# A decoder layer on eight cores: second layer norm from sums of z and of its squares, last projection in two column halves

### Which function is being tuned?

```python
r = alpha * h + peer_ffn(h, w_q, sub_keys, u_tab, v_tab)
ple = sigmoid(r @ w_ple_gate + b_ple_gate) * (p @ w_ple_proj)
x = layer_norm(r + ple, ln2_g, ln2_b)

def layer_norm(x, g, b):
    mu = mean(x)
    var = mean((x - mu) ** 2)
    return (x - mu) * rsqrt(var + 1e-5) * g + b
```

### Which lines change?

The weight w_ple_proj is stored as two column halves of two row blocks and loaded in four pieces of 256 KB instead of two of 512 KB; a row of a piece is 512 elements (2 KB) on each partition, before 1024 (4 KB). The projection runs as two halves into banks 2 and 6. For each half VectorE multiplies, then adds r with a sum; ScalarE squares each half with a sum. The mean and the mean of squares are matmuls that accumulate over the halves, and the variance is had as the mean of squares less the square of the mean, through the bias of the root. Centring is merged with the multiplication by the gain.

```diff
-    put("w_ple_proj", [P, KP, D], o)
+    put("w_ple_proj", [P, HALVES * KP, Q * HC], o)      # HALVES = 2, HC = 128
...
-            for k in range(KP):
+            for k in range(HALVES * KP):
                 pool.dma_start(m["w_ple_proj"][:, k], io["w_ple_proj"][:, k]).then_inc(loaded["w_ple_proj"][k], 16)
...
-            quartered(2, 0, DQ, lambda k: pT[:, k, :], "w_ple_proj").then_inc(s["proj_full"], 1)
-
-            nc.tensor.matmul(ps[0][:, 0:1], m["avg"][:], r_sum, start=True, stop=False)
-            pe.wait_ge(s["mean2_part"], 1)
-            nc.tensor.matmul(ps[0][:, 0:1], m["avg"][:], sums[:, 1:2], start=False, stop=True).then_inc(s["mean2_full"], 1)
-            pe.wait_ge(s["var2_part"], 1)
-            nc.tensor.matmul(ps[0][:, 2:3], m["avg"][:], squares[:, 1:2], start=True, stop=True).then_inc(s["var2_full"], 1)
+            for i in range(HALVES):
+                for k in range(KP):
+                    arrived(pe, "w_ple_proj", i * KP + k)
+                    for c in range(Q):
+                        last = nc.tensor.matmul(tile(PROJ_BANKS[i], c, 0, HC), pT[:, k, :],
+                                                m["w_ple_proj"][:, i * KP + k, c * HC:(c + 1) * HC],
+                                                start=(k == 0), stop=(k == KP - 1))
+                last.then_inc(s["proj_full"], 1)
+            for i in range(HALVES):
+                pe.wait_ge(s["mean2_part"], i + 1)
+                last = nc.tensor.matmul(ps[0][:, 0:1], m["avg"][:], sums2[:, i:i + 1], start=(i == 0), stop=(i == HALVES - 1))
+            last.then_inc(s["mean2_full"], 1)
+            for i in range(HALVES):
+                pe.wait_ge(s["var2_part"], i + 1)
+                last = nc.tensor.matmul(ps[3][:, 0:1], m["avg"][:], squares2[:, i:i + 1], start=(i == 0), stop=(i == HALVES - 1))
+            last.then_inc(s["var2_full"], 1)
...
-            spread(1, m["z2"][:], s["centred2"], s["var2_part"], s["var2_full"], s["std2_ready"])
+            nc.scalar.activation(warm[:, 0:1], ident[:, 0:1], ACT.Sqrt)
+            for i in range(HALVES):
+                half = slice(i * HC, (i + 1) * HC)
+                act.wait_ge(s["mean2_part"], i + 1)
+                nc.scalar.activation(m["squared"][:, half], m["z2"][:, half], ACT.Square,
+                                     accum_out=squares2[:, i:i + 1]).then_inc(s["var2_part"], 1)
+            act.wait_ge(s["bias2_ready"], 1)
+            act.wait_ge(s["var2_full"], 1)
+            nc.scalar.activation(root[:, 1:2], ps[3][:, 0:1], ACT.Sqrt, bias=var_bias).then_inc(s["std2_ready"], 1)
...
             nc.vector.scalar_tensor_tensor(out=m["r"][:], in0=m["h"][:], scalar=ALPHA, in1=ps[7][:, 0:DQ],
-                                           op0=ALU.mult, op1=ALU.add, accum_out=r_sum).then_inc(s["r_ready"], 1)
+                                           op0=ALU.mult, op1=ALU.add).then_inc(s["r_ready"], 1)
...
-            dve.wait_ge(s["proj_full"], 1)
             dve.wait_ge(s["ple_sig"], 1)
-            nc.vector.scalar_tensor_tensor(out=m["z2"][:], in0=m["ple"][:], scalar=1.0, in1=ps[2][:, 0:DQ], op0=ALU.mult,
-                                           op1=ALU.mult, accum_out=sums[:, 1:2]).then_inc(s["mean2_part"], 1)
+            dve.wait_ge(s["r_ready"], 1)
+            for i in range(HALVES):
+                half = slice(i * HC, (i + 1) * HC)
+                dve.wait_ge(s["proj_full"], i + 1)
+                dv.done(nc.vector.tensor_tensor(m["z2"][:, half], m["ple"][:, half], ps[PROJ_BANKS[i]][:, 0:HC], ALU.mult))
+                dv.wait(dve)
+                nc.vector.scalar_tensor_tensor(out=m["z2"][:, half], in0=m["z2"][:, half], scalar=1.0, in1=m["r"][:, half],
+                                               op0=ALU.mult, op1=ALU.add, accum_out=sums2[:, i:i + 1]).then_inc(s["mean2_part"], 1)
             dve.wait_ge(s["mean2_full"], 1)
-            nc.vector.scalar_tensor_tensor(out=m["z2"][:], in0=m["z2"][:], scalar=ps[0][:, 0:1], in1=m["r"][:],
-                                           op0=ALU.subtract, op1=ALU.add).then_inc(s["centred2"], 1)
-            dve.wait_ge(s["centred2"], 1)
-            scale_and_shift(1, m["z2"][:], R_LN2, s["std2_ready"], m["y_out"][:], s["out_ready"])
+            dv.done(nc.vector.tensor_scalar(mean_neg, ps[0][:, 0:1], -1.0, None, ALU.mult))
+            dv.wait(dve)
+            nc.vector.scalar_tensor_tensor(out=var_bias, in0=ps[0][:, 0:1], scalar=mean_neg, in1=ln_eps, op0=ALU.mult,
+                                           op1=ALU.add).then_inc(s["bias2_ready"], 1)
+            dve.wait_ge(s["mean2_part"], HALVES)
+            dv.done(nc.vector.scalar_tensor_tensor(out=m["y_out"][:], in0=m["z2"][:], scalar=ps[0][:, 0:1], in1=rows[:, R_LN2, :],
+                                                   op0=ALU.subtract, op1=ALU.mult))
+            dve.wait_ge(s["std2_ready"], 1)
+            dv.done(nc.vector.reciprocal(root[:, 1:2], root[:, 1:2]))
+            dv.wait(dve)
+            nc.vector.scalar_tensor_tensor(out=m["y_out"][:], in0=m["y_out"][:], scalar=root[:, 1:2], in1=rows[:, R_LN2 + 1, :],
+                                           op0=ALU.mult, op1=ALU.add).then_inc(s["out_ready"], 1)
...
+    ple_proj = tall(i["w_ple_proj"][0]).reshape(P, KP, Q, HALVES, HC).transpose(0, 3, 1, 2, 4)
...
-        "w_ple_proj": tall(i["w_ple_proj"][0]),
+        "w_ple_proj": ple_proj.reshape(P, HALVES * KP, Q * HC),
```

More of the change, by code:

```diff
@@ L51 @@
 WE = 4
+HALVES = 2
+HC = DQ // HALVES
+PROJ_BANKS = (2, 6)
 ROUTE_BANKS = ((4, 5, 6), (0, 1, 3))
@@ L208 @@
           "w_gate0": 1, "w_gate1": 1, "w_br": 2, "w_out": 4, "subk": 1, "pwq0": 4, "pwq1": 4, "w_ple_gate": KD,
-          "w_ple_proj": KP}
+          "w_ple_proj": HALVES * KP}
 SIGNALS = (
@@ L217 @@
     "qm_split sig_ready probs_ready probsT_ready yT_ready mergedT_ready hT_ready hrep_ready pq_ready pqT_ready "
-    "ckv_root cq_root std_ready std2_ready centred centred2 gate_exp gelu_ready ple_sig rT_even rT_odd "
+    "ckv_root cq_root std_ready std2_ready centred bias2_ready gate_exp gelu_ready ple_sig rT_even rT_odd "
     "zeroed consts_made ckv_ready k_roped q_roped ckvT_ready cqT_ready qm_roped nmax_ready gate_biased y_ready merged_ready "
@@ L249, in program @@
     sums, squares, root = (small[:, 32 + 2 * i:34 + 2 * i] for i in range(3))
-    r_sum = small[:, 38:39]
+    sums2, squares2, mean_neg, var_bias = small[:, 74:76], small[:, 76:78], small[:, 78:79], small[:, 79:80]
     nbest, total, inverse = small[:, 64:66], small[:, 66:68], small[:, 68:70]
```

### What does the profiler show before the change?

One profiled execution on the slowest core, in us unless ns is written; L12 is line 12 of the kernel. 1 busy time (PEld: TensorE's weight loads), 2 busy tenths in 40 slices (PEclk: granted clock), 3 DMA queues, 4 the chain that ended last, 5 costly groups with the idle time before them and its releaser, 6 DMA issues.

```text
span 248.3 us, 2998 instructions; the slowest of 8 cores (246.0 to 248.3 us)
## 1 busy us (share of the span) xinstructions
PE 148.0 (60%) x1235; PEld 66.0 (27%) x1235; DVE 81.8 (33%) x246; ACT 41.1 (17%) x109; POOL 41.0 (17%) x45
## 2 busy tenths in 40 slices
PE   1999999999987964565570063322333343335762
PEld 1753448447444521322130010000000000000312
DVE  1003004000112210206619864444444444447103
ACT  2033014003226430101040300000000000002131
POOL 0000000000000000000272074223343434720000
PEclk9997989989889997599655555555555555555595
DMA  6999999999999999999999999999999999999930
GB/s 172 254 334 335 330 343 356 360 338 333 335 318 340 334 335 350 347 344 343 318 341 332 350 340 343 322 301 335 356 325 335 358 342 339 335 323 341 306 140 21
DMA packets 11396, 78.87 MB, mean 318 GB/s; under 512 B 1268, under 2 KB 1396, under 8 KB 4340
## 3 DMA queue, kind: packets, MB, share of 16 engines
q1 hardware_dynamic: 5480, 41.47, 50.1%
q0 software_dynamic: 5904, 37.23, 44.4%
HBM read 78.56 MB, written 0.13 MB: 317 GB/s over the span
## 4 chain that ended last, share of the span: by engine, by line
DMA 49%; PE 32%; DVE 6%; POOL 3%; issue 3%; SPq 2%; ACT 2%; POOLq 0%; DVEq 0%
DMA uv<-uv_dram,expert 22%; DMA pwq<-pwq_dram 13%; PE bank L349 13%; DMA w_ple_proj<-w_ple_proj_dram 9%; PE bank L362 8%; DMA w_ckv<-w_ckv_dram 4%; SPq L282 2%; POOL uv L314 2%; PE bank L547 2%; PE bank L367 2%; PE bank L438 2%; PE bank L383 1%; PE bank L430 1%; DVE uv L859 1%; POOL w_ple_gate L337 1%
## 5 line engine op out<-in xcount | busy, mean ns | idle before, releaser
L547 PE MATMUL bank<-uv,w_diag 128*32 128x256 f32 x256 | 34.6, 634 | 66.3 <-DVE w_diag L851 66.0
L314 POOL DMA_INDIRECT uv<-uv_dram,expert x30 | 32.3, 1077 | 173.7 <-DVE expert L825 122.0
L859 DVE SCALAR_TENSOR_TENSOR uv<-uv,h_rep 128x1024 f32<-128x1024 f32 x32 | 39.2, 1228 | 42.9 <-DMA uv<-uv_dram,expert 42.6
L547 PEld LDWEIGHTS bank<-uv,w_diag 128*32 128x32 f32 x256 | 6.5, 140 | 94.5 <-DVE w_diag L851 93.3
L666 ACT ACTIVATE act_gelu<-act 128x1 f32<-128x1 f32 x32 | 6.5, 204 | 81.5 <-DVE uv L859 81.5
L349 PE MATMUL bank<-w_k,xT 128*128 128x512 f32 x32 | 16.4, 678 | 0.0
L362 PE MATMUL bank<-pwq,hT 128*32 128x256 f32 x128 | 10.9, 483 | 7.7 <-DMA pwq<-pwq_dram 7.7
L349 PE MATMUL bank<-w_v,xT 128*128 128x512 f32 x32 | 15.0, 632 | 0.0
L377 PE MATMUL bank<-w_ckv,xT 128*128 128x288 f32 x32 | 10.9, 507 | 5.5 <-DMA w_ckv<-w_ckv_dram 5.5
L377 PEld LDWEIGHTS bank<-w_ckv,xT 128*128 128x128 f32 x32 | 7.6, 244 | 8.3 <-issue 5.9
L851 DVE TENSOR_SCALAR w_diag<-consts,act_gelu,gates 128x32 f32<-128x32 f32 x32 | 9.5, 297 | 0.1
(11 more groups left out here) (205 smaller groups left out, 157.6 us busy)
## 6 DMA issues: line engine op xcount, KB each, us to landing
w_gate<-w_gate_dram SPq DMA_DIRECT2D x2, 4096.0 KB, 37.8
pwq<-pwq_dram SPq DMA_DIRECT2D x8, 1024.0 KB, 26.0
w_br<-w_br_dram SPq DMA_DIRECT2D x2, 2048.0 KB, 23.5
w_out<-w_out_dram SPq DMA_DIRECT2D x4, 1024.0 KB, 19.5
w_ple_gate<-w_ple_gate_dram POOLq DMA_DIRECT2D x5, 512.0 KB, 20.3
w_k<-w_k_dram SPq DMA_DIRECT2D x2, 1024.0 KB, 11.6
w_q<-w_q_dram SPq DMA_DIRECT2D x1, 2048.0 KB, 17.3
w_cq<-w_cq_dram SPq DMA_DIRECT2D x1, 2048.0 KB, 23.1
```

The lines of the kernel that those rows point to most:

```text
L314: pool.indirect_dma_start(out=dst, out_offset=None, in_=table, in_offset=bass.IndirectOffsetOnAxis(ap=index, axis=0)).then_inc(arrived, 16)
L547: last = nc.tensor.matmul(tile(7, c, 0, DQ), m["w_diag"][:, g % WE, :], m[f"uv{g % SLOTS}"][:, D + c * DQ:D + (c + 1) * DQ], start=(g == 0 ...
L859: nc.vector.scalar_tensor_tensor(out=u, in0=u, scalar=1.0, in1=m["h_rep"][:], op0=ALU.mult, op1=ALU.mult, accum_out=m["act"][:, g:g + 1]). ...
```

### How long did it take before?

| what | value |
|---|---|
| median time of 3 runs | 249.98 us |
| profiled execution, its own time | 250.77 us |
| its span, slowest core (core 5) | 248.3 us |
| spans of the 8 cores | 246.0 to 248.3 us |
| busy on core 5: TensorE / VectorE / ScalarE | 148.0 / 81.8 / 41.1 us |
| DMA, mean over the span | 318 GB/s |
| share of the chain that ended last: DMA / TensorE / VectorE | 49% / 32% / 6% |
| first loads (0 to 12 us): packets, MB | 1230, 2.51 |

### What did the forecast say?

The prediction took the end as bound by a load, then a serial chain. The chain, 4.52 us cut to 3.3 to 3.7, gains 0.8 to 1.2; the load costs 0.1 to 0.4; likeliest net 0.8: 249.2 us, range 248.4 to 250.5.

### Did it help?

Run time stayed within half a per cent, down by 0.46%.

The kernel became faster: 249.13 us median (248.47 to 249.54, 10 runs) against 250.15 us before (249.94 to 250.99, 10 runs) in the same series, ratio 0.9954, 95% interval 0.994 to 0.9967. By the ratio that is 0.46%, or 1.15 us of 250.15; the two medians differ by 1.02 us. The profiled execution took 249.02 us; its slowest core is core 3 with a span of 246.9 us (before: core 5, 248.3 us).

What follows compares the result with a forecast made beforehand.

Steps and rivals of the forecast that it cites:

- Direction and place: Last few microseconds: everything ahead of the last weight piece's landing unchanged, chain behind it shorter; faster by over 0.2%, chance 0.64.
- The time: Whole kernel: net gain of 0.8 us likeliest, giving 249.2 us, range 248.4 to 250.5.
- The sum of the new chain: From the last projection matmuls to the last vector instruction: 3.3 to 3.7 us instead of 4.52.
- the queue on TensorE: Ahead of the variance matmul: matmuls of the mean and first half add up to 0.4 us.
- The 0.6: Behind the squares at the kernel's end: the variance matmul takes 0.6 us.
- the path that I counted: Behind the last piece: projection, product, sum, squares, variance matmul, root, reciprocal, scaling; 3.3 to 3.7 us with gaps.
- Small terms: Behind the last piece: half a projection 0.45 us, product of 128 columns 0.29, sum with accumulator 0.37.
- The load: End of the projection weight's load: rows of 2 KB make the last piece land 0.1 to 0.4 us later.
- my term: Last weight load: a 2 KB row costs half of a 4 KB row's 156 ns plus a little; 0.1 to 0.4 us.
- the rival: Last weight load: 2 KB rows cost 137 ns, 4.4 us instead of 2.5, time near 250.9; slower by over 0.2%: 0.15.

### Why was the prediction right, and which terms were off?

**The main cause.** The kernel is faster because the serial chain behind the last piece of the last weight is about a microsecond shorter: 4.09 us before and 3.07 us after on cores whose TensorE kept 2.4 GHz, 4.52 and 3.08 on the slowest core of each. The time fell by 1.15 us (ratio 0.9954, interval 0.994 to 0.9967), and in a second series with the unchanged edit the ratio was 0.9945 (0.9923 to 0.9966). There the mean span of all cores fell by 1.19 us and the mean chain behind the last piece by 1.14.

**Direction and place: right.** I held that everything ahead of the last landing stays and that the chain behind it shortens. The landing on the slowest core was 241.60 and 241.68 us.

**The time: nearer than the working earned.** I forecast 249.2 us and 249.13 was measured. But I took a gain of 0.8 us off a base of 249.98, and the gain was 1.15 us, or 1.02 between medians, off a base of 250.15 in the series that was measured. The chain came out shorter than I had counted and the load cost less, so the gain was larger than forecast; a base 0.17 us higher hid part of that. That the two times agree to 0.07 us is luck.

**The sum of the new chain: too long.** I counted 3.3 to 3.7 us; it measured 3.08. The step that failed was the path itself. I led the chain through squares, variance matmul and root, with 0.6 us for that matmul and up to 0.4 more for matmuls queued ahead of it. On the slowest core it runs through the mean, two one-column vector instructions (0.17 and 0.22 us), the merged centring and gain (0.40 on the chain), reciprocal and scaling. I had counted the mean's matmul as hidden beside the squares and the centring as taken out; the mean's matmul is on the chain, 0.40 us, and the centring lives on inside the multiplication by the gain. The variance side ends at 244.07 us, just ahead of VectorE's 244.12. It is shorter than I counted: the squares of half a tile with their sum took 0.40 us (counted 0.48), and the queue on TensorE cost almost nothing at 2.4 GHz, as the four short matmuls of the variance end at 243.71, 0.44 us after the squares' sum at 243.27, where a pair alone takes 0.38. The 0.6 was the duration at 1.2 GHz. On the two cores where the clock had fallen, the path that I counted is the one seen: the variance's matmuls hold 0.71 and 0.87 us of the chain, and the stretch is 3.33 and 3.50 us, within the counted range.

**Small terms: partly off.** Half a projection came to 0.47 (counted 0.45), half a product to 0.30 (0.29), the half sum with its accumulator to 0.31 rather than 0.37, since the read of 0.08 us begins before the instruction that fills it has ended. So a half is not half: the product took 0.42 us at 256 columns and 0.29 at 128, and halving saves 0.13. The Trainium skill, "VectorE: DVE Perf Modes", section "The TRN2 errata — SBUF-src ops pay a fixed extra latency per instruction", gives (N+151)/0.96 ns for an fp32 addition of two tensors, exact at 512 and 2048 columns; an estimate worked out from it is 424 ns for 256 columns and 291 for 128. The traces agree with it for multiplications of two tensors, with 0.42 us (y_out before, 256 columns) and 0.29 us (z after, 128 columns).

**The load: its cost did not appear, for a reason I had not seen.** I allowed 0.1 to 0.4 us for rows of 2 KB. Pieces half as large landed 0.63 to 0.65 us apart instead of 1.25, so the projection's weight takes 2.5 to 2.6 us instead of 2.50, at most 0.1 more. But no packets of 2 KB were made: the profiles count 2944 packets from 2 to 8 KB both before and after, where one packet for each row of 2 KB would have added 256, and at the end the last engine moved 8 packets of 4 KB in 1.2 us, about 0.15 us each, as before (156 ns). Two rows went in one packet. So neither my term (a row of 2 KB costs half of 156 ns plus a little) nor the rival (it costs 137 ns, worked out from the rate of the first microseconds) was put to the test here, and no run shows what a packet of 2 KB costs at the end of this load.

**What each part gives.** On cores at 2.4 GHz, the sums of z and of its squares in one full width alone shorten the chain by 0.35 us, column halves with a weight in four parts under the old norm by 0.27, and both by 1.02. The missing 0.40 is their joint effect: with the old norm only the product of the second half stands behind the last landing in half width, while centring and squares stay full; with the sums, product, sum and squares all do. Part of the 0.40 is something else: each of the two kernels with one edit has a small delay that the change lacks. With the halves and the old norm, TensorE works through the matmuls of r's sum and of both halves' sums behind the projection, and from the projection's end to the centring it is 0.92 us, as with the full width (0.93), although the product is half as wide. With the sums in full width VectorE starts 0.12 us after the projection's end, before 0.03. The four parts are needed for it: with the new norm and halves but the weight in two parts the chain took 3.70 us, hardly less than without halves (3.74), because both halves then wait for the same piece. In time the sums alone are less sure than in the chain: ratio 1.0028 (0.9999 to 1.0057) in one series and 0.9962 (0.994 to 0.9983) in another, and the two intervals do not overlap; why is open. Halves alone gave 0.997 (0.9944 to 0.9995).

**The clock is a part, not the cause.** Before, the granted clock fell to 0.50 (1.2 GHz) ahead of the last matmuls' end on five cores and lengthened the stretch by up to 0.43 us (4.52 against 4.09); after, it did so on two cores of eight, by up to 0.43 (3.50 against 3.07). Means over cores are 4.23 and 3.16, so of a mean gain of 1.07 us some 0.05 is clock. Between the slowest cores of the two profiles the clock's share is larger: 0.43 us of 4.52 less 3.08. The gain of 1.02 stands between cores of equal clock.

What stays open is why the last landing itself scatters by 2 us between cores of one execution, before and after (239.4 to 241.7 in both). It is wider than the effect. Nothing was tried on it.

### What carries over to other kernels?

Count a chain behind a last transfer twice, once along each engine's side, and take the longer. Work on the side that is not last costs nothing, even where it is more instructions; here the two sides ended at 244.07 and 244.12 us, so shortening one of them alone would now give next to nothing. Splitting a last tile pays if the transfer is split the same way, and if most of what follows can be done per half: a norm by sums of z and of its squares makes it so, at the price of two one-column vector instructions. Before charging a load for shorter rows, look whether its packets became smaller: here they did not. Where the gain is under the scatter of a landing, judge the edit by the chain's length on every core, and the time by many executions.

### What did the runs show of the hardware?

- The end of this load goes at the pace of one DMA engine: on the slowest core after, from 240.0 to 241.2 us, 8 packets of 4 KB moved at 27 GB/s, about 0.15 us each and a share of 0.07 of 16 engines. Equal pieces then land at equal distances (1.25 us for 512 KB, 0.63 to 0.65 us for 256 KB) though the other engines are idle.
- A load issued by GpSimd whose rows are 2 KB long, stored 8 KB apart, went in packets of 4 KB, two rows in each: a core's packets from 2 to 8 KB number 2944 with rows of 4 KB and 2944 with rows of 2 KB, at 78.87 and 78.88 MB.
- A float32 matmul of a 128x128 weight with one column shows as two instructions, which take 0.38 us at a granted clock of 1.00 and 0.59 at 0.50. Two such pairs one behind the other took 0.58 us on core 3 of the kernel after and 0.99 us on its core 0, where the clock fell to 0.50 and whose stretch is 0.43 us longer for it. Timeline of core 0, and a window of it:

```profile
240.84 0.41 PE L573 MATMUL bank<-small,avg 128*128 128x1 f32 x2 [0.43 <-DVE z L898]
241.11 0.99 PE L577 MATMUL bank<-small,avg 128*128 128x1 f32 x4
...
241.20:242.20 1.00, 0.90 (x5) 0.81 (x4) 0.77 (x3) 0.02 (x2) 0.00 (x0) 0.50 0.00 0
```

- A multiplication of two tensors on VectorE takes 0.42 us at 256 columns (before, core 5) and 0.29 at 128 (after, core 3). The read of VectorE's accumulator overlaps its instruction: 0.31 us for both, where the two rows show 0.29 and 0.08. Timelines, the first line of the kernel before and the others of the kernel after:

```profile
243.98 0.42 DVE L686 TENSOR_TENSOR y_out<-z,rows 128x256 f32<-128x256 f32 x1
...
242.21 0.29 DVE L896 TENSOR_TENSOR z<-ple,bank 128x128 f32<-128x128 f32 x1 [0.56 <-PE bank L566]
...
242.53 0.29 DVE L898 SCALAR_TENSOR_TENSOR z<-z,r 128x128 f32<-128x128 f32 x1
...
242.75 0.08 DVE L898 DVE_READ_ACCUMULATOR z<-z,r 128x1 f32 x1
```
